# Order of the attention loads and of the first norms, and the home of one partial sum, in a macaron block on eight cores

### What is the reference?

```python
x = x + 0.5 * swiglu(rmsnorm(x, g1), ffn1_w1, ffn1_w3, ffn1_w2)
z = rmsnorm(x, g) @ w_in                 # u, v_s, q, k, v_a, f_logit
y = concat(spatial_gating(u, v_s), forgetting_attention(q, k, v_a, f_logit))
x = x + (rmsnorm(y, per group of 64) * out_g) @ w_out
x = x + 0.5 * swiglu(rmsnorm(x, g2), ffn2_w1, ffn2_w3, ffn2_w2)
return rmsnorm(x, final_norm_g)

def swiglu(h, w1, w3, w2):
    return (silu(h @ w1) * (h @ w3)) @ w2
```

### What does the change do?

In attention the loads of the keys and values of chunk c+1 are issued right behind the queries of chunk c, instead of all ahead of the queries of chunk 2. At the start six rows of x instead of four are loaded ahead of the first weights, all eight norms are issued ahead of the first weight cast and weight sums, and ScalarE scales the odd rows. In both feed-forwards the sum `r7 + Y` is written back to r7 in SBUF, with two such buffers, instead of over bank X; so it does not wait for the SiLU that reads X, and the waits that guard X and r7 move. The pieces of the second weights are issued in units 1 to 17, two units in three, instead of in units 2 to 13.

```diff
 pool_body:
-                if b == 0 and 2 <= f < 14:
-                    self.pool_w2(e, f - 2)
+                if b == 0 and 1 <= f < 19 and f % 3:
+                    self.pool_w2(e, 2 * (f // 3) + f % 3 - 1)
 pe_unit:
         if n >= 2:
-            e.wait_ge(F.m2, n - 1)
+            e.wait_ge(F.sil1, n - 1)
 pe_body, ahead of the second product:
                 if q == 0:
+                    e.wait_ge(F.sil1, NFF * i + 21)
                     e.wait_ge(F.m2, NFF * i + 21)
...
                 elif q == 1:
+                    e.wait_ge(F.sil1, NFF * i + 22)
                     e.wait_ge(F.m2, NFF * i + 22)
+    def act_hbf(self, e, rl):
+
+        r = self.g0 + rl
+        e.wait_ge(self.F.rstd, r + 1)
+        e.wait_ge(self.F.hbf, r)
+        if r >= 2:
+            e.wait_ge(self.F.tp, r - 1)
+        e.activation(out=self.hbf[r % 2][:, :], in_=self.xbuf(rl)[0][:, :], func=AF.Copy,
+                     scale=self.rstd[:, rl:rl + 1]).then_inc(self.F.hbf, 1)
 dve_m2:
-        ... in0=self.sil[1][n % 2][:, :], in1=self.X[n % 2][:, :], op=ALU.mult).then_inc(self.F.m2, 1)
+        ... in0=self.sil[1][n % 2][:, :], in1=self.r7[n % 2][:, :], op=ALU.mult).then_inc(self.F.m2, 1)
 dve_unit:
-        if n >= 1:
-            e.wait_ge(F.c22, n)
-        e.tensor_tensor(out=self.r7[:, :], in0=v1[:, :], in1=Z[:, :], op=ALU.add).then_inc(F.r7, 1)
+        if n >= 2:
+            e.wait_ge(F.m2, n - 1)
+        e.tensor_tensor(out=self.r7[n % 2][:, :], in0=v1[:, :], in1=Z[:, :], op=ALU.add).then_inc(F.r7, 1)
...
         e.wait_ge(F.r7, n + 1)
-        e.wait_ge(F.sil1, n + 1)
-        e.tensor_tensor(out=X[:, :], in0=self.r7[:, :], in1=Y[:, :], op=ALU.add).then_inc(F.c22, 1)
+        e.tensor_tensor(out=self.r7[n % 2][:, :], in0=self.r7[n % 2][:, :], in1=Y[:, :], op=ALU.add).then_inc(F.c22, 1)
 attention, sp_body:
         self.sp_ys(e, 1)
-        self.sp_k(e, 3)
-        self.sp_v(e, 3)
-        self.sp_ys(e, 2)
-        for c in range(4, NCH):
-            self.sp_k(e, c)
-            self.sp_v(e, c)
         for n in range(self.N):
             for c in range(2, NCH):
                 if n == self.start_of(c - 1) + 1:
                     self.sp_q(e, c)
+                    if c < NCH - 1:
+                        self.sp_k(e, c + 1)
+                        self.sp_v(e, c + 1)
+                if n == self.start_of(c - 1) + 1 and c == 2:
+                    self.sp_ys(e, 2)
 sp_prog:
-        for rl in range(4):
+        for rl in range(6):
             A.sp_load_x(e, rl)
         A.sp_load_w(e, 0)
-        for rl in range(4, 8):
+        for rl in range(6, 8):
             A.sp_load_x(e, rl)
 pool_prog:
-        for rl in range(4):
+        for rl in range(8):
             A.pool_norm(e, rl)
         A.pool_prep(e, 0)
-        for rl in range(4, 8):
-            A.pool_norm(e, rl)
         A.pool_prep(e, 1)
 act_prog:
-        for rl in range(4):
+        for rl in range(8):
             A.act_norm(e, rl)
+            if rl % 2 == 0 and rl > 0:
+                A.act_hbf(e, rl - 1)
         A.act_prep(e, 0)
-        for rl in range(4, 8):
-            A.act_norm(e, rl)
+        A.act_hbf(e, 7)
         A.act_prep(e, 1)
 dve_prog:
         A.dve_norm(e, 0)
         for r in range(8):
-            if r < 7:
+            if r % 2 and r < 7:
                 A.dve_norm(e, r + 1)
             A.dve_evac(e, r)
```

More of the change, by code:

```diff
@@ L119, in __init__ @@
         self.v1 = [at("v1%d" % i, [128, 512], F32, tmp + 2048 * i) for i in range(2)]
-        self.u2, self.r7 = at("u2", [128, 512], F32, tmp + 4096), at("r7", [128, 512], F32, tmp + 6144)
+        self.u2 = at("u2", [128, 512], F32, tmp + 4096)
+        self.r7 = [at("r7%d" % i, [128, 512], F32, o) for i, o in enumerate((tmp + 6144, (203776, 69760)[p]))]
         self.sil = [[at("sil%d%d" % (j, i), [128, 512], F32, sl + 4096 * j + 2048 * i) for i in range(2)] for j in range(2)]
@@ L465, in dve_norm @@
         e.wait_ge(self.F.rstd, r + 1)
+        if r > 0:
+            e.wait_ge(self.F.hbf, r)
         if r >= 2:
@@ L511, in dve_m2 @@
         e.wait_ge(self.F.c22, n + 1)
-        e.tensor_tensor(out=self.aTt[:, f, 512:1024], in0=self.sil[1][n % 2][:, :], in1=self.X[n % 2][:, :], op=ALU.mult).then_inc(self.F.m2, 1)
+        e.tensor_tensor(out=self.aTt[:, f, 512:1024], in0=self.sil[1][n % 2][:, :], in1=self.r7[n % 2][:, :], op=ALU.mult).then_inc(self.F.m2, 1)
     def dve_unit(self, e, n, f):
```

### Where does the old version spend its time?

How to read it: one execution, slowest core, us unless ns; L and a number is a source line. 1 busy time by engine, 2 the same in 40 slices (tenths; PEclk the granted TensorE clock), 3 DMA queues, 4 the chain that set the end, 5 groups by cost and what they waited for, 6 DMA issues and landing times.

```text
span 2696.9 us, 50935 instructions; the slowest of 8 cores (2680.1 to 2696.9 us)
## 1 busy us (share of the span) xinstructions
PE 2569.0 (95%) x16520; PEld 1269.1 (47%) x16520; DVE 1552.5 (58%) x2427; ACT 1343.3 (50%) x1742; POOL 1141.7 (42%) x1017
## 2 busy tenths in 40 slices
PE   4889999999999999999899999989899999999998
PEld 2334444444444444445465555554344444444443
DVE  6564674675574478786332222436656765765762
ACT  3350451352252245555799999975423532542531
POOL 5671582483372245343111000217725733752740
PEclk9999999999999999998999999999999999999999
DMA  5963453454446543437432222327734534544422
GB/s 169 215 219 125 175 207 134 164 196 157 149 174 155 142 129 123 134 98 177 111 96 72 83 85 86 113 89 227 238 129 161 191 144 154 192 152 155 177 99 102
DMA packets 114226, 397.47 MB, mean 147 GB/s; under 512 B 12848, under 2 KB 48304, under 8 KB 90928
## 3 DMA queue, kind: packets, MB, share of 16 engines
q1 hardware_dynamic: 106064, 377.35, 41.4%
q0 software_dynamic: 7904, 16.86, 3.9%
HBM read 343.00 MB, written 68.03 MB: 152 GB/s over the span
## 4 chain that ended last, share of the span: by engine, by line
PE 69%; ACT 8%; DMA 6%; POOL 5%; issue 5%; DVE 4%; SPq 2%; DVEq 0%; ACTq 0%; POOLq 0%
PE A_X L33 11%; PE C_X L33 11%; ACT D_PT L1446 8%; PE A_Y L317 7%; PE C_Y L317 7%; PE A_X L317 5%; PE A_Z L317 5%; PE C_Z L317 5%; PE D_pS L33 5%; PE C_X L317 4%; PE B_pP L33 3%; DMA A_stg<-f1w 3%; DMA C_stg<-f2w 2%; PE D_pY L33 2%; PE D_pO L33 2%
## 5 line engine op out<-in xcount | busy, mean ns | idle before, releaser
L1446 ACT ACTIVATE D_PT<-D_pS 128x1536 bf16<-128x1536 f32 (+2 forms) x384 | 492.3, 1350 | 56.0 <-PE D_pS L33 53.8
L33 PE MATMUL A_X<-A_W2h,A_aT 128*128 128x512 bf16 x1408 | 309.9, 379 | 0.1
L251 POOL TENSOR_TENSOR A_ring<-A_stg 128x1024 bf16<-128x1024 f32 x88 | 208.1, 2364 | 218.7 <-DMA A_stg<-f1w 144.6
L317 PE MATMUL C_Y<-C_S,C_ring 128*128 128x512 bf16 x1056 | 260.6, 381 | 16.9 <-DVE C_X L534 16.8
L317 PE MATMUL A_Y<-A_S,A_ring 128*128 128x512 bf16 x1056 | 260.5, 381 | 16.7 <-DVE A_X L534 16.6
L1319 POOL TENSOR_TENSOR D_rr<-D_ss,G_mhalf 128x4 f32<-128x4 f32 x64 | 65.3, 1021 | 465.2 <-DVE D_ss L1469 465.2
L251 POOL TENSOR_TENSOR C_ring<-C_stg 128x1024 bf16<-128x1024 f32 x88 | 208.1, 2365 | 107.4 <-PE C_Y L317 56.4
L33 PEld LDWEIGHTS D_pO<-D_V,D_PT 128*128 128x128 bf16 x4224 | 178.1, 98 | 85.8 <-issue 14.3
L33 PEld LDWEIGHTS A_X<-A_W2h,A_aT 128*128 128x128 bf16 x1408 | 136.4, 98 | 159.6 <-issue 1.2
L33 PE MATMUL D_pO<-D_V,D_PT 128*128 128x65 bf16 x4224 | 192.7, 194 | 3.8 <-issue 1.5
L33 PE MATMUL D_pS<-D_qc,D_Kb 70*128 70x512 bf16 (+3 forms) x672 | 178.7, 355 | 17.8 <-ACT D_PT L1446 17.4
(11 more groups left out here) (169 smaller groups left out, 4500.6 us busy)
## 6 DMA issues: line engine op xcount, KB each, us to landing
A_stg<-f1w SPq DMA_DIRECT2D x88, 1024.0 KB, 5.3
C_stg<-f2w SPq DMA_DIRECT2D x88, 1024.0 KB, 5.4
A_xres<-x SPq DMA_DIRECT2D x32, 512.0 KB, 4.1
x1s<-A_xres SPq DMA_DIRECT2D x32, 512.0 KB, 3.0
B_xin<-x1s SPq DMA_DIRECT2D x32, 512.0 KB, 6.9
D_xres<-x1s SPq DMA_DIRECT2D x32, 512.0 KB, 3.3
x2s<-D_xres SPq DMA_DIRECT2D x32, 512.0 KB, 3.0
C_xin<-x2s SPq DMA_DIRECT2D x32, 512.0 KB, 5.1
```

The costliest lines, as they stand in the source:

```text
L33: return e.matmul(out, lhsT=lhsT, rhs=rhs, start=first, stop=last)
L251: e.tensor_tensor(out=rg[:, 3:5, :, :], in0=st[:, 1, :, :].rearrange("p (m k) f -> p m k f", m=2), in1=st[:, :, 0:4, :], op=ALU.subtract). ...
L317: ins = e.matmul(out[n % 2][:, :], lhsT=rg[:, block, k, :], rhs=moving[:, k, :], start=first and k == 0, stop=k == 3, skip_group_check=True)
L1446: e.activation(out=self.PT[n % 3][:, 0:width], in_=self.pS[n % 2][:, 0:width], func=AF.Exp).then_inc(self.s_P, 1)
```

### How long did it take before?

| what | value |
|---|---|
| time, median of 3 | 2696.67 us (2695.4 to 2927.55) |
| profiled execution, its own time | 2698.4 us |
| span of its slowest core | 2696.9 us |
| TensorE matmul busy | 2569.0 us, 95% of the span |
| VectorE busy | 1552.5 us, 58% |
| ScalarE busy | 1343.3 us, 50% |
| GpSimd busy | 1141.7 us, 42% |
| moved by the DMA engines | 397.47 MB, 147 GB/s |

### What was predicted before the run?

The prediction took TensorE, busy for 95% of the span, to bound the kernel. Attention 10, start 9 and 7 in each feed-forward's first block sum to 33 us, from 2697 to 2664 us, range 2648 to 2682.

### Did it help?

Faster: a run takes 0.67% less time than it did.

The changed kernel takes 2680.95 us (median of 5, 2677.4 to 2683.24), and its ratio to the kernel before is 0.9933 with a 95% interval of 0.9915 to 0.995: 18 us less than the 2699 us at which this ratio puts the kernel before.

A forecast was written before the change was run, and what follows sets the result against it.

The forecast's parts named there:

- the order of the attention loads: Attention: queries of the third chunk, issued ahead of later keys and values, save the 8.4 us wait: 8 us plus 2 of slow clock.
- The step that failed: First block of each feed-forward: fourth sum freed from the SiLU, second weights spread over 18 units, 7 us in each stage.
- The wait of 10.02 us: First block of each feed-forward: the fourth sum's SiLU on ScalarE stands behind a weight cast waiting this long for its load.
- The second miss: Start: norms first and half the scaling on ScalarE bring the first product from 42.58 to near 31 us; counted 9 us.
- way to slower: Product reading both operands from SBUF slows beside GpSimd; with 0.3 us on TensorE in each of 176 units, about 2717 us.

### Why was the prediction wrong in its sum, though right in its direction and its range?

The main cause of the gain is the order of the attention loads: the queries of the third chunk are no longer issued behind all later keys and values. Put alone into the kernel before, it took the ratio to 0.9965 (0.9951 to 0.9978), 6 to 13 of the 18 us, and it shortened the stretch from the first scores to the third chunk of keys from 64.4 to 51.0 us. The forecast for it was 10 us, 8 of a wait for queries and 2 of slow clock. Both are in the traces: the wait of 8.4 us is gone, and from 1300 to 1320 us the granted clock (PEclk, the third number from the end) is 1.00 instead of 0.79 (windows of the kernel before, then of the changed one):

```profile
1300.00:1320.00 20.00, 15.51 (x170) 9.15 (x171) 5.80 (x14) 12.54 (x10) 2.01 (x2) 0.79 0.34 93
```

```profile
1300.00:1320.00 20.00, 19.24 (x246) 11.61 (x242) 7.93 (x18) 18.43 (x15) 3.45 (x4) 1.00 0.16 58
```

That is full speed throughout instead of half speed for some 8 of the 20 us, about 4 of them after the wait had ended at 1304.17 us, so about 2 us lost (an estimate from these rows; the clock was 0.57 from 1300 to 1310 us and 1.00 after). In the kernel before SyncE was busy until 1289.4 us with issuing the loads that stood ahead, at 2 to 4 us each; the queries' load left only then and took another 14.63 us.

The total was forecast at 33 us and measured at 18 us. The 2681 us lay inside the range of 2648 to 2682 us at its very edge, which is luck as much as forecast: one term held, two did not. The change stayed within 2% as forecast.

The step that failed is the one on the first block of each feed-forward. It said that freeing the fourth sum from the SiLU, and spreading the second weights, would give 7 us in each stage. The whole change gave nothing there: the first block of C took 145.1 us against 144.5 us, and that of A, counted from the start of its second unit, 143.4 us against 144.3 us (means of the cores). The row of TensorE's waits named VectorE's sum, but behind it stood the loads of weights, and they came hardly sooner: the load for the last unit of A landed at 176.4 us instead of 177.6 us, although the first product began 6.9 us earlier. With ten of the twelve pieces of second weights left out, and all else as changed, ScalarE's waits for weights from 45 to 200 us fell from 45.1 to 16.7 us, and the first blocks by 12.0 and 10.3 us. TensorE's waits moved from the sum to ScalarE's copy of the next unit's X, which stands behind the same cast; the prediction had named that copy and still counted 7 us.

The two parts of that step fared differently in C. The spread of the pieces was worth about 3 us there: 141.3 and 142.5 us in the two kernels that have it with the sum in its old bank, against 145.0 and 145.1 us in the two that have neither part. By the same means the sum's new home took this back: 145.1 us with both, and with the sum put back the whole kernel kept its time (0.9928 against 0.9933).

The wait of 10.02 us that the prediction read was also not for second weights alone. That load of weights was issued at 121.27 us and landed at 139.75 us, behind three loads of x rows on the same queue. By the means of the cores the load of that unit took 17.2 us before, 12.1 us in the changed kernel, and still 11.8 us with ten of the twelve pieces left out.

The second miss is the start. Its first product came 6.9 us earlier (35.6 instead of 42.6 us on the slowest cores) and not 11 us. The prediction had moved the scaling of the rows away from GpSimd's sums of weights, but not VectorE's sums of rows: four of these took 1.99, 1.20, 1.37 and 2.37 us at 26 to 33 us beside GpSimd's sums, where four took 0.42 us each at 20 to 22 us, which is 5.2 us more. Of the lead 2.9 us were left at the next product, because VectorE's sums of rows then ran beside GpSimd's sums of weights and took 1.19 to 2.78 us instead of 0.42 us each. When stage A ended the lead was 3.7 us by the mean of the cores. The forecast had 9 us. One execution each doesn't fix the 3.7 us: the kernel with the attention order alone, whose A is that of the kernel before, ended A 3.8 us later than it. The four kernels with the new start and all weights ended A at 906 to 908 us and the three with the old start at 911 to 915 us, so the start kept some 5 us (an estimate from these means).

The prediction's way to slower also took part: that VectorE's product of the SiLU with the sum slows beside GpSimd once the sum, and so both operands, lie in SBUF. It came true on VectorE: 1.49 us on average in the first block of A and 1.67 us in that of C, where it took 0.68 us before, and at most 3.37 us. It did not come true on TensorE as feared: behind the first block both stages kept their lengths (716.5 and 716.7 us, 730.4 and 729.6 us), where VectorE was busy for 410 of 655 us (250 to 905 us). In the first blocks it cost at most 1 to 3 us by the means: with the SiLU of Z kept in PSUM, so that the product took 0.685 us again, the first block of C took 143.7 us instead of 145.1 us, and with the sum back in its old bank 142.5 us.

The Trainium skill, page "SBUF — State Buffer", section "Who interferes with whom", says that a VectorE instruction with two SBUF inputs contends with a GpSimd instruction that reads SBUF, and one with at most one such input, outside the two-port modes, does not. The traces agree on both: 3.15 us for the product that started beside a GpSimd sum, and 0.685 us for the same product with one operand in PSUM.

```profile
170.87 3.15 DVE L527 TENSOR_TENSOR A_aT<-A_sil,A_r 128x512 bf16<-128x512 f32 x1
...
171.09 2.37 POOL L252 TENSOR_TENSOR A_ring<-A_stg 128x1024 bf16<-128x1024 f32 x1
```

That is the changed kernel's timeline, start us and us ahead of each instruction.

Open is how the rest of the gain, about 9 us beyond the attention order by the ratios, divides between the start and the spread of the second weights. With the attention order kept and one of the two added the ratios were 0.9946 and 0.9938, with both 0.9928, and these intervals overlap. The traces of the kernel before and the changed one, one execution each, show 3.7 us of it at the end of the first stage, no more than two executions of the same code differed there, and none in the first block of the last.

### What carries over to other kernels?

A load that is needed soon goes ahead of loads that are needed late, also on the engine that issues them: look at when it leaves the issuing engine, not only at how long it flies. When a wait names an engine, ask what that engine waited for; where it ends at a load, removing a link between gives only what the load allows, and leaving part of the loads out, once, shows how much that is. Before an operand moves from PSUM to SBUF, look at what GpSimd reads at that time.

### What did the runs show that was not expected?

From 1250 to 1300 us of the kernel before, with the DMA engines busy (share 1.00), SyncE took 2 to 4 us to issue one load of keys or values, against 0.33 us for the next queries in a quieter stretch of the changed kernel (1289.68 us, share 0.28 from 1285 to 1290 us). Busy DMA engines alone don't explain it: from 120 to 140 us of the changed kernel, where the share was 1.00 as well, loads of weights and of x rows took 0.33 to 0.44 us to issue. What holds SyncE is not shown. VectorE's three sums of 128x512 in bf16, at 0.42 us each when GpSimd is idle, took up to 2.78 us beside it. GpSimd pays too: its second sum of weights took 1.425 us on average in the steady blocks of A instead of 1.168 us once the product read SBUF, and its busy time rose from 1141.7 to 1185.5 us without any gain or loss on TensorE in those blocks.
